# Eight-core decoder block: x in one plain piece of 64 tokens and two bounded indirect loads, early and late blocks paired

### What is the reference?

```python
def reference(x, norm_mix_g, w_in, conv_w, norm_conv_out_g, norm_attn_out_g, w_out, norm_ffn_g,
              peer_w_query, peer_sub_keys1, peer_sub_keys2, peer_down, peer_up, final_norm_g):
    h = rmsnorm(x, norm_mix_g)
    b_gate, c_gate, h_c, q, k, v = split(h @ w_in)                  # 6 parts of 512
    y_conv = b_gate * causal_dwconv3(c_gate * h_c)
    y_attn = causal_attention(q, k, v)                              # 8 heads of 64
    x = x + concat([rmsnorm(y_conv, norm_conv_out_g), rmsnorm(y_attn, norm_attn_out_g)]) @ w_out
    x = x + peer_ffn(rmsnorm(x, norm_ffn_g), ...)  # 8 heads, each: best 16 of 128 x 128 experts,
                                                   # sum of gate * gelu(down[e] . x) * up[e]
    return rmsnorm(x, final_norm_g)
```

### What does the change do?

x is cut into four pieces of 64 tokens, each laid out by feature chunk. The first piece, with the columns of gains and taps ahead of it, is a plain load by ScalarE. The second piece and the last two together are two indirect loads by GpSimd, whose row numbers come from a small input of each core: a row number of 128 is beyond the bound and moves nothing. A core whose block sees none of a piece's tokens has such numbers for it; VectorE writes zeros there first. Block 0 and 1 need the first piece alone, blocks 2 and 3 the first two, blocks 4 to 7 all four. All stream pairs are now issued by SyncE. Core 2i has block i and core 2i+1 block 7-i.

```diff
+PIECE = 64
+PIECES = T // PIECE
+HEAD = COLUMNS
...
-def loaded_by_act(n):
-
-    return n < RING and n % 4 == 2
...
+def block_of(core):
+
+    return core // 2 if core % 2 == 0 else CORES - 1 - core // 2
...
-        x_cols = sb("x_cols", [P, KC * T + COLUMNS])
-        x_T = x_cols[:, 0:KC * T].rearrange("p (k t) -> p k t", t=T)
-        cols = x_cols[:, KC * T:KC * T + COLUMNS]
+        x_cols = sb("x_cols", [P, HEAD + KC * T])
+        x_T = x_cols[:, HEAD:].rearrange("p (j k t) -> p k j t", k=KC, t=PIECE)
+        cols = x_cols[:, 0:COLUMNS]
+        piece_rows = sb("piece_rows", [P, 2], u32)
...
             for n in range(0, UNITS, 2):
-                if loaded_by_act(n):
-                    continue
...
+            pool.wait_ge(rows_loaded, 16)
+            pool.wait_ge(rest_zeroed, 1)
+            for j, (target, rows_T) in enumerate(((pieces(1, 2), mid_T), (pieces(2, PIECES), far_T))):
+                pool.indirect_dma_start(
+                    target, None, rows_T, bass.IndirectOffsetOnAxis(ap=piece_rows[:, j:j + 1], axis=0),
+                    bounds_check=P - 1, oob_is_err=False).then_inc(rest_loaded, 16)
...
-            act.dma_start(x_cols[:, :], all_T).then_inc(x_loaded, 16)
-            for n in range(0, RING, 2):
-                if loaded_by_act(n):
-                    load_pair(act, n)
+            act.dma_start(piece_rows[:, :], seen_rows).then_inc(rows_loaded, 16)
+            act.dma_start(x_cols[:, 0:HEAD + KC * PIECE], head_T).then_inc(head_loaded, 16)
             act.preload_act_table(ACT.Sqrt)
-            act.wait_ge(x_loaded, 16)
+            act.wait_ge(head_loaded, 16)
+            act.wait_ge(rest_loaded, 32)
             for k in range(1, KC, 2):
-                act.activation(h_T[:, k, :], x_T[:, k, :], ACT.Copy, scale=g_mix[:, k:k + 1]).then_inc(h_by_act, 1)
+                act.activation(h_pieces[:, k], x_T[:, k], ACT.Copy, scale=g_mix[:, k:k + 1]).then_inc(h_by_act, 1)
...
+            dve.memset(pieces(1, PIECES), 0.0).then_inc(rest_zeroed, 1)
...
-            dve.wait_ge(x_loaded, 16)
+            dve.wait_ge(head_loaded, 16)
+            dve.wait_ge(rest_loaded, 32)
...
+    def seen_rows(needed):
+        rows = [np.where(first < needed, np.arange(P), P) for first in (PIECE, 2 * PIECE)]
+        return np.ascontiguousarray(np.stack(rows, axis=1).astype(np.uint32))
...
-    for core in range(CORES):
-
-        own = np.arange(core * OWN, (core + 1) * OWN)
+    for block in map(block_of, range(CORES)):
+
+        own = np.arange(block * OWN, (block + 1) * OWN)
...
+        needed = max(HALO + OWN, own[-1] + 1)
```

More of the change, by code:

```diff
@@ L59, in share_of, with block_kernel @@
     return g // GROUP if g < late else late // GROUP + g - late
-def loaded_by_act(n):
-    return n < RING and n % 4 == 2
 def home(g):
     return (UNITS // 2 + g) % HOMES
-def block_kernel(nc, all_T, stream, keys, gains, experts, out):
+def block_of(core):
+    return core // 2 if core % 2 == 0 else CORES - 1 - core // 2
+def block_kernel(nc, head_T, mid_T, far_T, seen_rows, stream, keys, gains, experts, out):
     f32, f32r, u32, i32 = mybir.dt.float32, mybir.dt.float32r, mybir.dt.uint32, mybir.dt.int32
@@ L84, in block_kernel, with pieces @@
         ring = sb("ring", [P, RING, D])
-        x_cols = sb("x_cols", [P, KC * T + COLUMNS])
-        x_T = x_cols[:, 0:KC * T].rearrange("p (k t) -> p k t", t=T)
-        cols = x_cols[:, KC * T:KC * T + COLUMNS]
+        x_cols = sb("x_cols", [P, HEAD + KC * T])
+        x_T = x_cols[:, HEAD:].rearrange("p (j k t) -> p k j t", k=KC, t=PIECE)
+        cols = x_cols[:, 0:COLUMNS]
+        piece_rows = sb("piece_rows", [P, 2], u32)
+        def pieces(first, end):
+            return x_cols[:, HEAD + first * KC * PIECE:HEAD + end * KC * PIECE]
         h_T = sb("h_T", [P, KC, T])
+        h_pieces = h_T[:, :, :].rearrange("p k (j t) -> p k j t", t=PIECE)
         h_hi = sb("h_hi", [P, KC, T], f32r)
@@ L97, in block_kernel @@
         squares = squares_keys[:, :].rearrange("p (k t) -> p k t", t=T)
+        square_pieces = squares_keys[:, :].rearrange("p (k j t) -> p k j t", j=PIECES, t=PIECE)
         keys_sb = squares_keys[:, :].rearrange("p (h n) -> p h n", n=NKEYS)
@@ L209, in block_kernel @@
         keys_loaded = [sem(f"keys_loaded{r}") for r in range(ROUNDS)]
-        x_loaded, gains_loaded, own_turned, own_ready, out_stored = map(
-            sem, ("x_loaded", "gains_loaded", "own_turned", "own_ready", "out_stored"))
+        rows_loaded, head_loaded, rest_zeroed, rest_loaded, gains_loaded, own_turned, own_ready, out_stored = map(
+            sem, ("rows_loaded", "head_loaded", "rest_zeroed", "rest_loaded", "gains_loaded", "own_turned", "own_ready",
+                  "out_stored"))
         unit_used, memsets_done, iota_ready, consts_ready, tri_ready = map(
@@ L378, in _ @@
             high(SPLIT0 + 1)
-            act.activation(squares, x_T[:, :, :], ACT.Square).then_inc(x_squared, 1)
+            act.activation(square_pieces, x_T, ACT.Square).then_inc(x_squared, 1)
             for n in range(SPLIT0 + 2, V0 + 2):
@@ L491, in _ @@
             dve.tensor_scalar(tri[:, :], distance[0:OWN, 0:OWN], float(P), NEG, ALU.is_gt, ALU.mult).then_inc(tri_ready, 1)
-            dve.wait_ge(x_loaded, 16)
+            dve.wait_ge(head_loaded, 16)
+            dve.wait_ge(rest_loaded, 32)
             for k in range(0, KC, 2):
-                dve.tensor_scalar(h_T[:, k, :], x_T[:, k, :], g_mix[:, k:k + 1], None, ALU.mult).then_inc(h_by_dve, 1)
+                dve.tensor_scalar(h_pieces[:, k], x_T[:, k], g_mix[:, k:k + 1], None, ALU.mult).then_inc(h_by_dve, 1)
             for half in range(2):
@@ L752, in _ @@
                 c, part = k // 2, slice(k % 2 * P, k % 2 * P + P)
-                done = pe.matmul(own_ps[c * OWN:(c + 1) * OWN, part], x_T[:, k, HALO:HALO + OWN], ident, start=True, stop=True)
+                done = pe.matmul(own_ps[c * OWN:(c + 1) * OWN, part], x_T[:, k, 0, HALO:HALO + OWN], ident, start=True, stop=True)
             done.then_inc(own_turned, 1)
@@ L903, in _ @@
                     for i in range(FILL[g]):
-                        pe.matmul(filler_ps, ones[:, :], x_cols[:, 0:QUARTER], start=True, stop=True)
+                        pe.matmul(filler_ps, ones[:, :], pieces(0, 1)[:, 0:QUARTER], start=True, stop=True)
                 sum_up(g)
@@ L941, with in_pieces @@
         axis=1))
-    def feature_major(rows):
-        features = rows.T.reshape(KC, P, len(rows)).transpose(1, 0, 2).reshape(P, -1)
-        return np.ascontiguousarray(np.concatenate([features, columns], axis=1))
+    def in_pieces(rows):
+        return rows.T.reshape(KC, P, PIECES, PIECE).transpose(2, 1, 0, 3).reshape(PIECES, P, KC * PIECE)
+    def seen_rows(needed):
+        rows = [np.where(first < needed, np.arange(P), P) for first in (PIECE, 2 * PIECE)]
+        return np.ascontiguousarray(np.stack(rows, axis=1).astype(np.uint32))
     n = np.arange(P)
@@ L965 @@
         hidden = np.where((order > own[-1]) | (order < 0), NEG, 0.0).astype(np.float32)
+        needed = max(HALO + OWN, own[-1] + 1)
+        parts = in_pieces(rows)
         in_maps.append({
-            "all_T": feature_major(rows), "gains": np.concatenate([gains, np.tile(hidden, (GROUPS, 1))], axis=1),
+            "head_T": np.ascontiguousarray(np.concatenate([columns, parts[0]], axis=1)),
+            "mid_T": np.ascontiguousarray(parts[1]),
+            "far_T": np.ascontiguousarray(np.concatenate([parts[2], parts[3]], axis=1)),
+            "seen_rows": seen_rows(needed),
+            "gains": np.concatenate([gains, np.tile(hidden, (GROUPS, 1))], axis=1),
             **shared})
-    names = ["all_T", "stream", "keys", "gains", "experts"]
+    names = ["head_T", "mid_T", "far_T", "seen_rows", "stream", "keys", "gains", "experts"]
     nc = bacc.Bacc("TRN2", target_bir_lowering=False, num_devices=CORES)
@@ L978 @@
              for c in range(CORES)]
-    return np.concatenate(parts).reshape(1, T, D)
+    return np.concatenate([parts[core] for core in sorted(range(CORES), key=block_of)]).reshape(1, T, D)
```

### Where does the old version spend its time?

How to read it: one execution, slowest core, us unless ns; L and a number is a source line. 1 busy time by engine, 2 the same in 40 slices (tenths; PEclk the granted TensorE clock), 3 DMA queues, 4 the chain that set the end, 5 groups by cost and what they waited for, 6 DMA issues and landing times.

```text
span 193.1 us, 2157 instructions; the slowest of 8 cores (190.4 to 193.1 us)
## 1 busy us (share of the span) xinstructions
PE 100.0 (52%) x844; PEld 52.9 (27%) x844; DVE 88.3 (46%) x215; ACT 39.4 (20%) x72; POOL 48.3 (25%) x43
## 2 busy tenths in 40 slices
PE   0049989999997655344227001674034430443852
PEld 0037977874443322112003000121001110111521
DVE  1027797200126500983340889884443535343451
ACT  0154927213232311041005012100000000000031
POOL 1000270400000000287330003533534434347000
PEclk9999999999999999975555555555555555555885
DMA  5999999999999999999999999999999999999940
GB/s 143 260 299 341 322 339 346 329 328 365 326 338 350 339 345 343 322 374 322 317 321 338 334 345 321 329 348 339 343 355 336 346 345 334 343 341 331 268 168 27
DMA packets 9090, 61.11 MB, mean 317 GB/s; under 512 B 1012, under 2 KB 1140, under 8 KB 2168
## 3 DMA queue, kind: packets, MB, share of 16 engines
q0 software_dynamic: 4896, 33.56, 51.2%
q1 hardware_dynamic: 3320, 21.12, 32.7%
q10 hardware_dynamic: 864, 6.31, 10.1%
HBM read 60.85 MB, written 0.13 MB: 316 GB/s over the span
## 4 chain that ended last, share of the span: by engine, by line
DMA 63%; PE 18%; POOL 7%; issue 5%; ACT 3%; DVE 2%; POOLq 1%; another core or an unknown queue 1%; ACTq 0%; DVEq 0%
DMA ring<-in_experts,expert 37%; DMA ring<-in_stream 20%; DMA ring<-in_experts,late_rows 5%; POOL ring L335 5%; PE psum L702 4%; PE psum L783 2%; PE psum L763 2%; PE psum L764 2%; PE psum L765 2%; POOL lo L272 1%; POOL ring L345 1%; ACT hi L370 1%; POOLq L76 1%; ACT squares_keys L379 1%; DVE ring L653 1%
## 5 line engine op out<-in xcount | busy, mean ns | idle before, releaser
L702 PE MATMUL psum<-ring,spread 128*32 128x256 f32 x256 | 30.2, 617 | 59.9 <-DVE spread L660 57.7
L335 POOL DMA_INDIRECT ring<-in_experts,expert x30 | 35.6, 1187 | 96.8 <-PE psum L702 55.7
L653 DVE SCALAR_TENSOR_TENSOR ring<-ring,x_wide 128x1024 f32<-128x1024 f32 x32 | 39.0, 1227 | 36.6 <-DMA ring<-in_experts,expert 35.2
L702 PEld LDWEIGHTS psum<-ring,spread 128*32 128x32 f32 x256 | 9.2, 153 | 79.8 <-DVE spread L660 73.2
L450 ACT ACTIVATE gelu<-dots,stats 128x2 f32<-128x2 f32 (+1 forms) x17 | 5.0, 295 | 79.6 <-DVE ring L653 79.6
L702 PE MATMUL psum<-ring,ffn_T 128*32 128x256 f32 x128 | 10.1, 432 | 11.5 <-DMA ring<-in_stream 11.0
L272 POOL TENSOR_TENSOR lo<-ring,hi 128x1024 fp32r<-128x1024 f32 x3 | 7.2, 2398 | 29.8 <-ACT hi L370 29.8
L717 PE MATMUL psum<-h_T,ring 128*128 128x256 f32 x16 | 5.5, 516 | 12.4 <-DVE h_T L495 12.4
L370 ACT ACTIVATE hi<-ring 128x1024 fp32r<-128x1024 f32 x7 | 7.3, 1053 | 4.4 <-DMA ring<-in_stream 2.5
L522 DVE TENSOR_REDUCE stats<-psum 128x2 f32<-128x512 f32 x1 | 0.7, 692 | 16.2 <-PE psum L804 16.2
L702 PEld LDWEIGHTS psum<-ring,ffn_T 128*32 128x32 f32 x128 | 3.5, 117 | 17.0 <-DMA ring<-in_stream 14.7
(11 more groups left out here) (163 smaller groups left out, 148.3 us busy)
## 6 DMA issues: line engine op xcount, KB each, us to landing
ring<-in_stream SPq DMA_DIRECT2D x18, 1024.0 KB, 21.3
ring<-in_stream ACTq DMA_DIRECT2D x5, 1024.0 KB, 32.0
x_cols<-in_all_T ACTq DMA_DIRECT2D x1, 1038.0 KB, 11.1
squares_keys<-in_keys SPq DMA_DIRECT2D x2, 512.0 KB, 14.1
ring<-in_stream SPq DMA_DIRECT2D x2, 512.0 KB, 19.9
ring<-in_experts,expert POOLq DMA_INDIRECT x30, 11.8
out_x<-x_att SPq DMA_DIRECT2D x1, 128.0 KB, 1.7
ring<-in_experts,late_rows POOLq DMA_INDIRECT x4, 11.4
```

The lines of the kernel that those rows point to most:

```text
L335: pool.indirect_dma_start(ring[:, 2 * home(g):2 * home(g) + 2, :].rearrange("p a d -> p (a d)"), None, experts, bass.IndirectOffsetOnAxis( ...
L653: dve.scalar_tensor_tensor(down_of(g), down_of(g), 1.0, x_wide[:, :, :].rearrange("p c n -> p (c n)"), ALU.mult, ALU.mult, accum_out=dots[ ...
L702: done = pe.matmul(target[c * OWN:(c + 1) * OWN, :], left, rows[:, c * QUARTER:(c + 1) * QUARTER], start=start, stop=stop)
```

### What were the times without the change?

| | |
|---|---|
| time, median of 3 runs | 195.47 us (194.74 to 195.57) |
| span of the profiled execution, slowest core (core 2) | 193.1 us |
| spans of all cores | 190.4 to 193.1 us |
| PE, DVE, ACT, POOL busy | 100.0, 88.3, 39.4, 48.3 us |
| HBM read | 60.85 MB, 316 GB/s over the span |
| queue of GpSimd (q0) | 33.56 MB, 51.2% of 16 engines' span |
| queue of SyncE (q1) | 21.12 MB, 32.7% |
| queue of ScalarE (q10) | 6.31 MB, 10.1% |
| chain that ended last | DMA 63%, PE 18%, POOL 7%, issue 5% |

### What happened to the run time?

The edit cost 4.4% of the run time.

The changed kernel took 203.46 us (median; 202.89 to 204.54), the kernel before 195.06 us beside it (194.25 to 195.57): a ratio of 1.0437, 95% interval 1.0408 to 1.0466. It is 8.4 us slower.

What follows compares the result with a forecast made beforehand. The prediction took the kernel as bound by its DMA nearly from end to end. About 1.0 us less from bytes if neighbours share their rate, nothing otherwise, and little else gave 194.5 us, range 192.8 to 196.3.

Steps and rivals of the forecast that it cites:

- The end is set by bytes and by the rate at which they come.: Whole kernel: DMA bounds it nearly end to end, core 2's engines 0.99 busy at 340 GB/s in the long expert stretch.
- x on the full cores an estimated 2 to 4 us later.: At the start, blocks 4 to 7: row numbers, then two waiting gathers, land x 2 to 4 us after the former 11.1 us.
- That should cost nothing: stream loads are issued far ahead, with a median of 21.3 us to landing.: After the start: x's delay of 2 to 4 us costs nothing, as engines keep work while TensorE starts late.
- The saved bytes, shared by neighbours, worth about 1.0 us.: Loading of x, blocks 0 to 3: fewer bytes save about 1.0 us if two neighbours share their rate, nothing otherwise.
- Bounded gathers that move nothing, taken as free.: Gathers at the start, blocks 0 to 3: skipped tokens counted as bytes saved, with no separate cost given for skipped rows.
- The strongest way to the other side: Gathers on full cores: 16 more pieces an engine, some 0.1 us each, cost about 1.5 us, making 197.0; slower by over 0.5%: 0.18.

### Why was the prediction wrong?

**The main cause.** x was complete 7 to 12 us later than before (19.3 to 23.0 us after the start, instead of 10.5 to 11.9), TensorE worked through keys and values that much later, and the ring's places came free too late to keep the DMA engines fed: from 40 to 60 us those of the slowest core were 0.55 busy instead of 0.99, which is 8.8 us of a kernel whose end its DMA sets. It was slower by 8.4 us. x was late because on a core whose stream queue is full, each packet of another queue goes with about one 8 KB stream packet, whatever its own size. The change cut x into more and smaller packets, put a load of row numbers ahead of them and made the gathers wait for it. Shown thus:

- A late x alone does it: the kernel before, with x issued behind two stream pairs and nothing else changed, took 204.0 us (one run) and had the same hole.
- Packets take turns one by one: while the row numbers (8 bytes a row) were loaded, their queue and the stream's started 36 and 36 packets from 3 to 4 us on core 3, then 30 and 30, then 30 and 30.
- The number of packets sets when x is complete: with x in three plain loads behind the row numbers, 36 packets an engine, it was complete at 20.4 to 21.8 us (200.9 us in all, ratio 1.032); with the same bytes in one load, 18 packets an engine with the row numbers, at 14.6 to 16.1 us (ratio 1.008).
- The gathers are quick when left alone: on core 7 they landed after 3.5 and 4.8 us with the stream held back, 9.2 and 12.2 us beside it. The serial wait for the row numbers (7.4 us for 1 KB) adds its part: with the numbers made on the chip the kernel took 197.8 and 198.1 us.

The turns are not all of it. On core 3 the row numbers kept the first gather from being issued until 9.1 us; then 5.0 us passed before its first packet, and the two gathers' 224 packets took 8.4 us in turns with the stream's 282. With the stream held back the 5.0 us were 1.8. What these 3 us beside the stream are is open.

The time follows the moment at which the latest core has x: 16.1 us, ratio 1.008; 18.9 us, 198.1 us beside 194.4; 21.8 us, ratio 1.032; 23.0 us, 1.044; 25.1 us, 204.0 us beside 194.4; 27.8 us (every second stream pair back on ScalarE's queue), 1.060. From the first to the last, x came 11.7 us later and the time grew by 5.2%, some 10 us: nearly one for each. With the stream held back, x at 15.7 us went with 1.027, as there the DMA engines idled before 18 us instead.

The Trainium skill has the turns in "DMA: Bandwidth & Descriptors", section "Queues, rings and completion order": an SDMA engine goes round-robin between the queue rows that have work, and drains a whole packet, typically some 9 to 17 descriptors, before it switches. The trace agrees on the round-robin, with the equal counts above. It differs on the size of a turn, if a descriptor is what the profile counts as a packet (one for a row, and one more for each engine and load). With turns of nine an engine would have sent its whole share of a load at once; but the packet that ends such a share first appears at 5.8 us, after 94 row numbers had gone from 2.9 us on, and the counts are equal within each microsecond. Here the turn is one such packet.

**Step by step.**

*"The end is set by bytes and by the rate at which they come."* Right for the kernel before, and the very reason for the loss: an idle DMA engine is lost time here.

*x on the full cores an estimated 2 to 4 us later.* This is the first step that failed: it was 10.7 us later on core 1 (22.43 against 11.72 us) and 12.2 us on core 3. The estimate spoke of small pieces and of a wait for the row numbers, but put no price on either. The rows of before held it: x in 128 rows of 8.3 KB, as large as the stream's, needed 11.1 us beside the stream. The row numbers, the first piece and the two gathers are 144, 144 and 224 packets, 3.6 times the 144 of x before, each with its turn to wait for. And the load that one would take for harmless, 1 KB, cost 7.4 us.

*"That should cost nothing: stream loads are issued far ahead, with a median of 21.3 us to landing."* The step that turned a late x into 8.4 us. A median over the whole kernel says nothing of the stage where the queue is shortest. In the kernel before, on core 2, the reload issued at 43.7 us, where keys and values end, landed 13.3 us later, a pair ahead of it included; in the kernel after, on core 3, those issued at 38.7 and 49.0 us landed after 7.0 and 4.7 us, and 4.7 us is what one pair takes with nothing ahead of it. With all of x in one load, it was complete 4.2 us later than before (16.1 against 11.9 us on the latest cores) and the loss was 0.8%; beyond that there was next to no cover.

*The saved bytes, shared by neighbours, worth about 1.0 us.* The sharing is real: beside an idle neighbour a core got 420 to 426 GB/s, beside a busy one 336. The Trainium skill says so in "HBM Reference", section "Specifications (TRN2)": the two cores of a domain share some 716 GB/s, about 358 each, and one alone reaches about 425. The trace agrees on the core alone; two together moved 672 GB/s, 6% less than the page has. But a saving in bytes is worth nothing on cores whose DMA engines then idle for some 9 us. Core 3 got 414 GB/s from 42 to 44 us, while core 2 brought nothing, and ran dry just the sooner (a DMA share of 0.05 from 45 to 50 us). What the pairing would bring with x in time, no run here shows.

*Bounded gathers that move nothing, taken as free.* They took 7.7 and 9.6 us to landing on core 2 beside the stream, 2.2 and 2.1 us with it held back, and sent 224 packets, as many as the gathers that move everything. Nothing starts on a light core until they have landed, so even core 0, with a quarter of x to bring, had it at 19.91 us.

*The strongest way to the other side* named the right thing, small pieces that take turns with the other queue, and got its victim wrong: it priced 16 pieces at 0.1 us as lost DMA time, 1.5 us. No run shows such a price: the DMA lost next to nothing from 5 to 40 us (shares of 0.95 to 1.02 in windows of 5 us on core 3), and 36 packets of 8 bytes took 2.0% of the 16 engines' time from 3 to 4 us, 0.009 us each. What was lost is x, by 12 us.

**A second, smaller part: TensorE's clock.** From scaled x to the first query matmul, cores 4 to 7 took 29.0 us and cores 0 to 3 took 31.4 to 32.3 us. The granted clock tells them apart:

```profile
40.00:45.00 5.00, 5.00 (x29) 3.76 (x29) 4.27 (x4) 3.58 (x5) 0.00 (x0) 0.66 0.86 306
```

That is core 3, at 0.66, a mean of stretches at 1.2 GHz (0.50 from 42 to 44 us) and at 2.4 GHz; cores 4 to 7 were at 1.00 in this window. TensorE had been busy since 23.5 us. Before, four cores had such a dip too, from 30 to 35 us (0.66 to 0.69), and one of them was core 3, at 190.7 us among the quickest, so there it did not set the end. Cores 1 and 3 now have both the latest x and the dip, and in all six runs one of them is the slowest. That the 2 us of the dip count once the slack is gone is argued, not shown.

### What carries over to other kernels?

Beside a full stream queue, count the packets that go one behind the other on a queue, not bytes: cutting a load into smaller pieces, or making it wait for a small load, delays it by a stream packet for each of its own. What everything waits for at the start goes in few large packets, ahead of all that is not needed as soon, and a conditional load that may move nothing still has its turns to wait for. How much lateness a prefetch covers is read where its queue is shortest, from the landing time of the reloads there, not from the median.

### What did the runs show of the hardware that was not expected?

- Two queues with work started as many packets as each other within each microsecond, though those of one held 8 bytes and those of the other 8 KB (36 and 36, 30 and 30, 30 and 30 from 3 to 6 us).
- A load of 1 KB (8 bytes to each partition) took 7.4 us to landing beside the stream; a store of 128 KB with nothing beside it took 1.7 us.
- An indirect load with all rows out of bounds took 9.6 us to landing beside the stream and 2.1 us without it; two such loads sent 224 packets, as many as two that moved 0.79 MB.
- The first packet of an indirect load started 4.6 to 5.1 us after its issue beside the stream, 1.7 to 1.9 us with the stream held back.
- A core alone on its pair moved 420 to 426 GB/s, with both at work 336 to 340 GB/s each, and the change from one to the other showed within a window of 2 us.
